# RMS norm sums moved to k tile 13 of the next stage, and the per-layer input prepared in the first MLP chunk

## The diff under test

The matmuls that sum the squares move from k tile 5 to k tile 13 of the first step of the stage after the norm. On VectorE and ScalarE the norm stood ahead of that step; it now stands between the step's first two splits. The last norm, ahead of the outputs, stays. The transposes of p and their split move from the end of the MLP to the middle of its first chunk; the split reads PSUM directly, without a copy to SBUF. The `w_ple` products rotate through three pairs of PSUM banks in place of two, and no longer wait for all of h at their start; the gate waits for six evictions in place of eight. `norm` on VectorE is renamed to `rms`.

```diff
+def ple_banks(S, q):
+
+    return (2 * (S // 2 % 2), 4, 2 * ((S // 2 + 1) % 2))[q % 3]
...
# sync_program: the load of cst1
-    sp.wait_ge(m.pl_done, 1)
+    sp.wait_ge(m.fu_done, 32)
     small(m.cst1[:], a["cst1"], m.l_c1)
...
# tensor_program
-    def k16(S, it, Xh, Xl, x_ready, X0, norm=None):
+    def k16(S, it, Xh, Xl, x_ready, X0, insert={}):
...
                     kt = 8 * half + k
+                    if 16 * u + kt in insert:
+                        insert[16 * u + kt]()
                     if kt % 2 == 0 and x_ready is not None:
                         pe.wait_ge(x_ready, X0 + (kt // 2 + 1))
-                    if norm is not None and u == 0 and kt == 5:
-                        norm_sum(norm)
...
-    k16(S_QKV, 0, *A, m.fl_done, 0, norm=0)
+    k16(S_QKV, 0, *A, m.fl_done, 0, insert={13: lambda: norm_sum(0)})
...
     def mlp(layer, S, S_P, S_G, X, Y, X0, U0):
-        k16(S, 0, *X, m.fl_done, X0, norm=1 + 2 * layer)
+        k16(S, 0, *X, m.fl_done, X0, insert={13: lambda: norm_sum(1 + 2 * layer)})
         with pe.Fori(1, 4) as t:
             k16(S, t, *X, None, 0)
+        pe.wait_ge(m.l_p, 32 * layer + 32)
+        for d in range(2):
+            for c in range(2):
+                tr(ps[:, 4 + d, 128 * c:128 * c + 128], m.ptok[:, c, 128 * d:128 * d + 128], 128)
+            last = tr(ps[:, 4 + d, 256:NT], m.ptok[0:NS, 2, 128 * d:128 * d + 128], NS)
+        last.then_inc(m.p_tr, 1)
         with pe.Fori(0, 4) as t:
             k16(S, t + 4, *Y, m.fu_done, U0)
...
-        pe.wait_ge(m.l_p, 32 * layer + 32)
-        for d in range(2):
-            for c in range(2):
-                tr(ps[:, 4 + d, 128 * c:128 * c + 128], m.ptok[:, c, 128 * d:128 * d + 128], 128)
-            last = tr(ps[:, 4 + d, 256:NT], m.ptok[0:NS, 2, 128 * d:128 * d + 128], NS)
-        last.then_inc(m.p_tr, 1)
         pe.wait_ge(m.pl_done, layer + 1)
-        pe.wait_ge(m.h_ready, 24 * layer + 24)
         for i in range(2):
             wh, wl = slot_parts(S_P, i, 2)
             pe.wait_ge(m.split_done, S_P + i + 1)
             for n in range(4):
                 q = 4 * i + n
-                b = 2 * ((S_P // 2 + n) % 2)
-                if q >= 2:
-                    pe.wait_ge(m.ple_ev, 8 * layer + q - 1)
+                b = ple_banks(S_P, q)
+                if q >= 3:
+                    pe.wait_ge(m.ple_ev, 8 * layer + q - 2)
+                else:
+                    pe.wait_ge(m.h_ready, 24 * layer + (24 if q == 2 else 23))
...
-        pe.wait_ge(m.ple_ev, 8 * layer + 8)
+        pe.wait_ge(m.ple_ev, 8 * layer + 6)
         with pe.Fori(0, 4) as t:
             k16(S_G, t, *X, m.fl_done, X0 + 8)
...
-    k16(S_INC, 0, *B, m.fl_done, 24, norm=2)
+    k16(S_INC, 0, *B, m.fl_done, 24, insert={13: lambda: norm_sum(2)})
...
# scalar_program
-    def k16(S, it, evac, more=True):
+    def k16(S, it, evac, more=True, norm=None):
 
         for u in range(2):
             if more or u == 0:
                 split(S, 2 * u + 2, it)
+                if norm is not None and u == 0:
+                    root(norm)
                 split(S, 2 * u + 3, it)
...
-        own.loop(3, 8, chunk)
+        k16(S, 0, up(0, 0), norm=1 + 2 * layer)
+        own.loop(4, 2, lambda t: k16(S, t, up(0, t)), first=1)
+        act.wait_ge(m.p_tr, layer + 1)
+        A(m.pTh[:], ps[:, 4:6, 0:NT], ACT.Copy).then_inc(m.ph_done, 1)
+        with act.Fori(0, 4) as t:
+            k16(S, t + 4, None)
+        own.loop(3, 8, chunk, first=1)
...
-        act.wait_ge(m.pt_done, layer + 1)
-        A(m.pTh[:], m.usq[:], ACT.Copy).then_inc(m.ph_done, 1)
...
# vector_program
-    def k16(S, it, evac, more=True, between=None):
+    def k16(S, it, evac, more=True, between=None, norm=None):
 
         for u in range(2):
             if more or u == 0:
                 split(S, 2 * u + 2, it)
+                if norm is not None and u == 0:
+                    rms(norm)
                 split(S, 2 * u + 3, it)
...
-        with dve.Fori(0, 3) as c:
+        k16(S, 0, up(0, 0), norm=1 + 2 * layer)
+        with dve.Fori(1, 4) as t:
+            k16(S, t, up(0, t))
+        dve.wait_ge(m.ph_done, layer + 1)
+        TT(m.pTl[:], ps[:, 4:6, 0:NT], f(m.pTh[:]), SUB).then_inc(m.pl_done, 1)
+        with dve.Fori(0, 4) as t:
+            k16(S, t + 4, down(t))
+        with dve.Fori(1, 3) as c:
...
-        dve.wait_ge(m.p_tr, layer + 1)
-        V.tensor_copy(m.usq[:], ps[:, 4:6, 0:NT]).then_inc(m.pt_done, 1)
-        dve.wait_ge(m.ph_done, layer + 1)
-        TT(m.pTl[:], m.usq[:], f(m.pTh[:]), SUB).then_inc(m.pl_done, 1)
         for i in range(2):
...
-                b, q = 2 * ((S_P // 2 + n) % 2), 4 * i + n
+                q = 4 * i + n
+                b = ple_banks(S_P, q)
                 V.tensor_copy(m.ple[:, 2 * q:2 * q + 2, :], ps[:, b:b + 2, 0:NT]).then_inc(m.ple_ev, 1)
             split(S_P, i + 2, 0)
```

More of the change, by code:

```diff
@@ L224, in semaphores @@
         "g_vns g_vm g_s2 g_o g_ds s2_done")
-    m.s8_done, m.u_done, m.fuh_done, m.fu_done, m.p_tr, m.pt_done = sems(
-        "s8_done u_done fuh_done fu_done p_tr pt_done")
+    m.s8_done, m.u_done, m.fuh_done, m.fu_done, m.p_tr = sems(
+        "s8_done u_done fuh_done fu_done p_tr")
     m.ph_done, m.pl_done, m.ple_mm, m.ple_ev, m.gt_raw, m.gt_act = sems(
@@ L1298, in scalar_program @@
         f_round(n, 0, C_MIX, m.Ah)
-    root(0)
     def conv(n, k, dst):
@@ L1322, in conv_after @@
         k16(S, t, lambda u: conv(t * 2 + (n + u - 1), (t * 2 + (u - 1), 1 - u), dst))
-    k16(S_QKV, 0, lambda u: conv(0, (0, 0), m.conv) if u else None)
+    k16(S_QKV, 0, lambda u: conv(0, (0, 0), m.conv) if u else None, norm=0)
     with act.Fori(1, 6) as t:
@@ L1436, in scalar_program @@
         k16(S_OUT, t, lambda u: f_round(t * 2 + u, 1, C_FFN, m.Ah))
-    root(1)
     def mlp(layer, S, S_P, S_G, Xh, Yh, F):
@@ L1473, in scalar_program @@
     mlp(0, S_FFN0, S_PLE0, S_GATE0, m.Ah, m.Bh, 2)
-    root(2)
     for t in range(2):
-        k16(S_INC, t, None)
+        k16(S_INC, t, None, norm=None if t else 2)
     split(S_KPE, 2, 0)
@@ L1555, in scalar_program @@
         k16(S_WO, t, lambda u: f_round(t * 2 + u, 4, C_FFN + 16, m.Bh))
-    root(3)
     mlp(1, S_FFN1, S_PLE1, S_GATE1, m.Bh, m.Ah, 5)
@@ L1614, in add_to_h, with rms @@
         TT(m.hT[:, ds(n * 2, 2), :], m.hT[:, ds(n * 2, 2), :], x, ADD).then_inc(m.h_ready, 1)
-    def norm(n):
+    def rms(n):
         dve.wait_ge(m.ss_mm, n + 1)
@@ L1653, in vector_program @@
     V.tensor_copy(m.hist[:, 16:32, :].rearrange("p k n -> p (k n)"), ps[:, 6, 0:384]).then_inc(m.hist_done, 1)
-    norm(0)
     r_p, r_s = m.rB[:, 0:SEQ], m.rB[:, SEQ:NT]
@@ L1693, in conv_section @@
         taps(2 * count + n - 1, 1, 4 * count - 2, col, tap)
-    k16(S_QKV, 0, conv(0), between=lambda u: taps(0, 0, 0, C_CONV, 24) if u else None)
+    k16(S_QKV, 0, conv(0), between=lambda u: taps(0, 0, 0, C_CONV, 24) if u else None, norm=0)
     k16(S_QKV, 1, conv(2), between=lambda u: taps(1 + u, 1 - u, 2 + 2 * u, C_CONV, 24))
@@ L1912, in vector_program @@
         k16(S_OUT, t, res(t))
-    norm(1)
     def mlp(layer, S, S_P, S_G, X, Y, F):
@@ L1974, in vector_program @@
     mlp(0, S_FFN0, S_PLE0, S_GATE0, (m.Ah, m.Al), (m.Bh, m.Bl), 2)
-    norm(2)
     for t in range(2):
-        k16(S_INC, t, ct(t))
+        k16(S_INC, t, ct(t), norm=None if t else 2)
     split(S_KPE, 2, 0)
@@ L2119, in vector_program @@
         k16(S_WO, t, res(t))
-    norm(3)
     mlp(1, S_FFN1, S_PLE1, S_GATE1, (m.Bh, m.Bl), (m.Ah, m.Al), 5)
-    norm(4)
+    rms(4)
     for k in range(KT):
```

## What the kernel has to compute

```python
def _rmsnorm(x, g):
    xf = x.astype(jnp.float32)
    xf = xf * lax.rsqrt(jnp.mean(xf * xf, axis=-1, keepdims=True) + EPS)
    return (xf * g.astype(jnp.float32)).astype(x.dtype)
...
        hn = _rmsnorm(h, norm_mix_g[i])
...
        h = h + mix
        h = h + jnp.square(jax.nn.relu(_rmsnorm(h, norm_ffn_g[i]) @ w_up[i])) @ w_down[i]
        h = h + (p[i] @ w_ple[i]) * jax.nn.sigmoid(h @ w_ple_gate[i])
```

## Baseline

| | us |
|---|---|
| runs | 3352.03, 3362.0, 3369.16 (median 3362.0) |
| span of the profiled execution | 3350.9 |
| TensorE matmuls busy (weight loads overlap) | 3069.6, 92% |
| VectorE, ScalarE, GpSimd busy | 1623.0, 1102.5, 129.7 |
| TensorE's share of the chain that ended last | 84% |
| first norm's sum at k tile 5, two matmuls, begins | 69.1 |
| its scale, reciprocal and last product on VectorE begin | 70.4, 70.9, 74.7 |
| that reciprocal, that last product | 1.953, 0.459 |

### Its profile

How to read it: one execution, slowest core, us unless ns; L and a number is a source line. 1 busy time by engine, 2 the same in 40 slices (tenths; PEclk the granted TensorE clock), 3 DMA queues, 4 the chain that set the end, 5 groups by cost and what they waited for, 6 DMA issues and landing times.

```text
span 3350.9 us, 53156 instructions
## 1 busy us (share of the span) xinstructions
PE 3069.6 (92%) x21870; PEld 2907.4 (87%) x21870; DVE 1623.0 (48%) x1732; ACT 1102.5 (33%) x1054; POOL 129.7 (4%) x139
## 2 busy tenths in 40 slices
PE   4999748998999999999989879989999999999987
PEld 3999726767999999999989778649999999999987
DVE  4664436654544444444446455435544444444454
ACT  2333332012342333323334224223333433334333
POOL 2000000000100000000002000001100000000012
PEclk9999966778999999999999989999999999999998
DMA  4544301013555555555544332365555555555542
GB/s 124 163 151 144 114 22 40 27 48 106 154 163 163 164 167 167 166 163 163 163 138 150 120 118 67 103 168 167 151 164 165 166 167 165 163 163 164 165 135 78
DMA packets 454687, 456.31 MB, mean 136 GB/s; under 512 B 22218, under 2 KB 440075, under 8 KB 453982
## 3 DMA queue, kind: packets, MB, share of 16 engines
q1 hardware_dynamic: 454608, 455.23, 44.1%
HBM read 446.97 MB, written 8.22 MB: 136 GB/s over the span
## 4 chain that ended last, share of the span: by engine, by line
PE 84%; DVE 8%; ACT 4%; issue 2%; DMA 1%; SPq 0%; POOL 0%; ACTq 0%; DVEq 0%; POOLq 0%
PE ps L1235 82%; PE ps L1242 2%; ACT Wh L1265 2%; DVE Wl L1587 1%; DVE acc L1683 1%; DVE Al L1610 0%; DVE TT L1859 0%; DMA W<-in_w_in_a 0%; SPq L461 0%; DVE S L1882 0%; DMA gw<-in_lru_wi 0%; DVE hT L1614 0%; POOL ssacc L2144 0%; DVE ckT L2071 0%; DVE hT L1647 0%
## 5 line engine op out<-in xcount | busy, mean ns | idle before, releaser
L1587 DVE TENSOR_TENSOR Wl<-W,Wh 128x2048 fp32r<-128x2048 f32 (+2 forms) x408 | 910.0, 2233 | 1121.7 <-ACT Wh L1265 1121.6
L1265 ACT ACTIVATE Wh<-W 128x2048 fp32r<-128x2048 f32 (+2 forms) x408 | 758.0, 1860 | 1179.1 <-PE ps L1235 1159.5
L1235 PE MATMUL ps<-Ah,Wh 128*128 128x288 f32 x3344 | 992.9, 297 | 35.4 <-DVE Wl L1587 33.7
L1235 PE MATMUL ps<-Ah,Wl 128*128 128x288 f32 x3344 | 991.4, 296 | 0.0
L1235 PE MATMUL ps<-Al,Wh 128*128 128x288 f32 x3344 | 990.9, 296 | 0.0
L1235 PE MATMUL ps<-Bh,Wh 128*128 128x288 f32 x2704 | 798.9, 295 | 11.5 <-DVE Bl L1900 10.3
L1235 PE MATMUL ps<-Bh,Wl 128*128 128x288 f32 x2704 | 800.7, 296 | 0.0
L1235 PE MATMUL ps<-Bl,Wh 128*128 128x288 f32 x2704 | 800.7, 296 | 0.0
L1235 PEld LDWEIGHTS ps<-Ah,Wh 128*128 128x128 f32 x3344 | 632.0, 189 | 40.4 <-DVE Wl L1587 30.0
L1235 PEld LDWEIGHTS ps<-Ah,Wl 128*128 128x128 f32 x3344 | 631.1, 189 | 0.3
L1235 PEld LDWEIGHTS ps<-Al,Wh 128*128 128x128 f32 x3344 | 630.8, 189 | 0.5
(11 more groups left out here) (382 smaller groups left out, 2333.4 us busy)
## 6 DMA issues: line engine op xcount, KB each, us to landing
W<-in_w_up SPq DMA_DIRECT2D x128, 1024.0 KB, 5.5
W<-in_w_down SPq DMA_DIRECT2D x128, 1024.0 KB, 5.3
W<-in_w_in_a SPq DMA_DIRECT2D x48, 1024.0 KB, 5.4
W<-in_w_ple_gate SPq DMA_DIRECT2D x32, 1024.0 KB, 5.3
W<-in_w_out_a SPq DMA_DIRECT2D x16, 1024.0 KB, 5.4
CK<-in_cache_ckv SPq DMA_DIRECT2D x64, 256.0 KB, 2.6
W<-in_w_o_c SPq DMA_DIRECT2D x16, 1024.0 KB, 5.4
W<-in_w_in_c SPq DMA_DIRECT2D x8, 1024.0 KB, 5.3
```

The costliest lines, as they stand in the source:

```text
L1235: return m.nc.tensor.matmul(out, w, x, start=start, stop=stop)
L1265: last = A(x, w, ACT.Copy)
L1587: last = TT(low, w, f(high), SUB)
```

## Timing with the edit

The edit saved 1.3% of the run time.

The changed kernel takes 3321.78 us (median of 4 runs, 3308.1 to 3326.12) against 3364.65 us of the kernel before on the same chip: ratio 0.9874, 95% interval 0.985 to 0.9897. Forecast were 3325 us, 3308 to 3342.

A forecast was written before the change was run, and what follows sets the result against it. Where the change acts, TensorE was taken to bound the kernel, with only the seams between stages open. Norms 14 us plus per-layer input 23 us make 37 us off 3362, so 3325 us, range 3308 to 3342.

The forecast's parts named there:

- The per-layer input: Seam from feed-forward to gate: input ready beforehand saves 12.5 us minus 1.1 us of transposes, 11.4 us a layer, 23 both.
- The waits that the forecast named: Seam before the gate, kernel before: 8.1 us waiting for pTl and some 3 us for evictions, within 28.8 us.
- the 96 products: Per-layer input and gate seam: 96 matmuls worth 12.9 us within the 28.8 us the seam took before.
- The norms: Both feed-forwards and latent projection: sum at k tile 13 removes 14.6 us of waits; 14 us counted as saved.
- The place of the norm on the other engines: VectorE, second split behind the norm: ends about 8.6 us after tile 13, needed at about 10 us, so fits.
- the strongest way to the other side: Norm between splits delays second split and evictions some 8 us in four stages; about 3370 us; slower given 0.02.

## Looking back

### Why the prediction was right, and which term was too small

The kernel became 42.9 us faster (3364.65 to 3321.78), forecast were 37. The main cause is that TensorE no longer stands still, and no longer loses clock behind the standstill, at two kinds of seams between stages: at three norms (ahead of the two feed-forwards and of the latent projection), which give 22.7 us, and at the per-layer input of both layers, which gives 22.0 us. Both are sums over three stretches of the trace, from each feed-forward's first matmul to its gate's and from the latent projection's first to the sums of its squares: with the norms moved alone they lost 7.13, 8.80 and 6.73 us; adding the early input then took another 10.99 and 11.05 us from the two feed-forward stretches. In the other order the shares are 24.4 us for the input and 20.3 for the norms.

**The per-layer input: right, in size and in its steps.** The forecast followed the order of evictions and splits behind the feed-forward and put the gate 12.5 us earlier, minus 1.1 us for the transposes of p that are now paid inside the MLP. Measured, the seam from the feed-forward's last matmul to the gate's first went from 28.8 to 16.3 us (28.6 to 16.3 in the second layer), and the feed-forward stretch that now holds the transposes is 1.13 us longer than without them (817.89 and 816.76). The waits that the forecast named, 8.1 and some 3 us, are not the whole of it. Windows of the seam in the kernel before and in the changed one (length, TensorE's busy time, ..., then the granted clock as a share of the full one, DMA share and GB/s):

```profile
1707.90:1736.70 28.80, 17.41 (x105) 16.49 (x102) 13.31 (x14) 6.40 (x6) 0.00 (x0) 0.82 0.32 107
```
```profile
1716.60:1732.95 16.35, 13.65 (x99) 12.96 (x97) 10.76 (x11) 4.62 (x4) 0.00 (x0) 1.00 0.44 135
```

TensorE stood still for 11.4 us and now for 2.7; 1.1 us of its busy time left with the transposes, and the remaining 2.7 us are the same 96 products at a granted clock that is 1.00 in place of 0.82. The forecast priced the 96 products at 12.9 us, 0.134 us each, which is the full clock, and so had this share in its 12.5 us without naming it. It came to 11.4 us a layer; adding the early input to the moved norms took 11.0. The forecast did not say which half of this part does it. With the input prepared early but two pairs of banks and the old waits the seam was 24.2 us: behind the 8.1 us wait for the input lay another for the last residual add, which then cost 5.0 us. The early input alone is worth some 4.6 us of the seam, the third pair of banks with its relaxed waits, which were not tried apart, another 7.9.

**The norms: right in direction, too small by 6 to 9 us.** The forecast counted the lengths of the waits for the sum of squares, 14 us for three norms, and put the clock behind them at nothing. The waits did go, but each cost more than its length. In the kernel before, the granted clock stood at 0.50, the lower level of 1.2 GHz, behind the 4.16 us wait, and 12 matmuls, the sum among them, filled 4.0 us there; in the changed kernel it stays at 1.00, and 4.0 us with the sum in them hold 30. Filling the old waits of the kernel before with matmuls that nobody reads kept the clock at 1.00 although the sum came no earlier, and gave 2.31, 2.46 and 2.53 us (first feed-forward, latent projection, second feed-forward). Wait and clock together, 4.16 + 2.31, 6.67 - 0.34 + 2.46 (0.34 us of that wait are left) and 3.84 + 2.53, make 6.5, 8.8 and 6.4 us; measured with the norms moved alone were 6.8, 8.8 and 6.6 us from the stage's first matmul on, ahead of the input's seam. This cost is no constant: where the same three waits were put back into the changed kernel, they cost about 1.8, 1.4 and 2.8 us more than their lengths, in each of two kernels; why the clock came back sooner there stays open. The Trainium skill tells in "TensorE: Matmul & The Clock Gate", section "HAM oscillation — how this bites in real kernels", of a kernel whose waits for DMA throttled the array again, so that the work behind each began cold; here the wait was for GpSimd's sum, and the trace agrees, with 0.50 behind 4.16 us of idle time.

**The place of the norm on the other engines: the forecast held.** It said that the norm between the two splits of the stage's first step still fits, by little more than a microsecond, the second split ending 8.6 us after the sum begins. In the trace the sum begins at 909.12 and that split ends at 915.12 + 2.29, 8.3 us later; TensorE comes to it at 918.9, 1.4 us behind its end, and shows no wait there. The split in the changed kernel's timeline of VectorE (start, duration):

```profile
915.12 2.29 DVE L1595 TENSOR_TENSOR Wl<-W,Wh 128x2048 fp32r<-128x2048 f32 x1
```

The loss that was named as the strongest way to the other side, a split made late by the norm in four stages, some 8 us each, did not come with the norm between the splits. A loss of that size does come when the sum is late and the norm stays ahead of both splits: 7.2 to 7.5 us a norm, 4.8 of them waiting. (The 3370 us given for that case are more than its terms make: four times 8 us on 3325 are 3357, and 37 us spent again are 3362.) With the norm between the splits but the sum at k tile 5 the old waits returned and 20.3 us of the gain were lost, as much as with the norm ahead of both splits. So the order is what lets the sum move and gives no gain of its own.

### What to carry to other kernels

Price an idle gap of TensorE as its length and what the clock costs behind it: here filling gaps of 3.8 to 6.7 us gave back 2.3 to 2.5 us each, and the same gaps in other kernels cost 1.4 to 2.8 us more than their length. A reduction whose inputs come late should be placed behind matmuls that are ready, and the work that hangs on it behind the operations that the next matmuls need first. Before moving one wait away, look for the one that it covers: here an 8.1 us wait for the per-layer input hid one of 5.0 us for the last residual add. And where a part of a program varies between executions, compare stretches and not whole times: the gated delta section alone differed by 16 us.

### What the runs showed of the hardware

A gap of 1.8 us, in the changed kernel ahead of the third group of 12 products of the per-layer input, left the granted clock at 1.00; gaps of 4.16 us (kernel before) and 5.04 us (the kernel with the input early but two pairs of banks) were followed by 0.50. Windows of the changed kernel from the input's first matmul to the gate, then of the kernel with two pairs of banks around its 5.0 us wait:

```profile
1716.60:1721.80 5.20, 3.41 (x26) 3.18 (x24) 2.96 (x2) 1.92 (x1) 0.00 (x0) 1.00 0.55 186
1721.80:1732.95 11.15, 10.24 (x73) 9.78 (x73) 7.80 (x9) 2.70 (x3) 0.00 (x0) 1.00 0.38 111
```
```profile
1700.00:1705.50 5.50, 0.52 (x4) 0.29 (x3) 2.96 (x2) 1.91 (x1) 0.00 (x0) 0.93 0.56 183
1705.50:1708.50 3.00, 2.94 (x12) 2.97 (x13) 0.76 (x1) 0.78 (x2) 0.00 (x0) 0.50 0.73 237
```

The Trainium skill, "TensorE: Matmul & The Clock Gate", section "What's actually happening", knows two levels of this clock, 1.2 and 2.4 GHz, set by how busy the engine has lately been; 0.50 and 1.00 in these rows are those two.
